# Two x tiles loaded apart, and gate/up begun on early weight halves: an encoder layer on one core

## The chip, the cores and the metric

The kernel runs on one core of a Trainium2 chip. The metric is the device time of one execution in microseconds, lower is better.

## What is computed

One layer of a bidirectional encoder, for a prompt of 256 tokens and a sample of 1024 (1280 in all, width 1024), float32 throughout:

```
mod = silu(c) @ w_ada + b_ada            # six rows of 1024 per sequence
u   = layer_norm(x) * (1 + sc1) + sh1
h   = u @ w_in                           # 1184 columns, then q, k, v of two head groups
mix = concat(rms(o_a), rms(o_m)) @ w_out
x   = layer_norm(alpha * x + g1 * mix)
u2  = layer_norm(x) * (1 + sc2) + sh2
f   = (silu(u2 @ w_gate) * (u2 @ w_up)) @ w_down
y   = layer_norm(alpha * x + g2 * f)
```

## The kernel before

Tokens go in ten tiles of 128 rows (NT = 10). Every float32 operand of a matmul is split into a high part in a reduced type and the low rest, and each product takes three matmuls (high by high, low by high, high by low; the helper `three`, lines 239 to 241). ACT makes high parts, DVE and POOL subtract to get low parts. The engines run side by side, each strictly in the order in which the program lists its instructions, and wait for each other by semaphores.

**Start** (`modulation` and `projections`). SP's queue loads tiles 0 and 1 of x (line 482), then the eight blocks of w_ada (1 MB each, line 276), then the tables and gains, then tile 2. DVE's list begins with `moments(0)`, `moments(1)`, `x_hat(0)`, `x_hat(1)`, `add_bias`, `columns` and the first low half of w_in; `moments(t)` waits for its tile of x. PE transposes `x_hat(0)` (line 565), multiplies the eight blocks of w_ada as they come (`multiply`, line 284), transposes the modulation row (line 289), transposes `x_hat(1)`, and then begins the input projection of tile 0, block by block of w_in (`h_first`). POOL's queue loads the w_in blocks into the places of w_ada blocks that have been multiplied (line 329); none goes out before six blocks are done. ACT takes the square roots for tiles 0 and 1, splits the first w_in block (line 301), and then makes u of tile 0 from the transposed x_hat (line 772, `u_t`), its high part, and the seven other blocks' high parts. DVE makes u's low part (line 1052) and the blocks' low parts (line 306).

**Output stage to gate/up** (`output`, `gate_up_parts`, `gate_up`). In the output stage each turn n multiplies tile n - 1 by w_out, normalises tile n - 2 (residual, `first_norm`, `second_norm` on DVE, `row_moments` on ACT), and transposes and modulates tile n - 3 (PE line 1794, ACT's `modulate` line 1862, DVE's `u_low` line 1953). Gate and up are one product of two-by-two blocks in seven multiplications per 128 columns f of the weights: product 1 is A11 B11, product 2 is A12 B21, and the others take sums of blocks: of the tokens (s1 to s4) and of the weights (t1, t2, t4 and B22 - B12). Even tiles give A11 and A12, odd tiles A21 and A22. Each product p is computed in two parts, for the first three tile pairs (part 0) and the last two (part 1). The products are multiplied in the order of `turns`: (1, part 0), (2, part 0), (1, part 1), (2, part 1), then 6, 5, 7, 4, 3. The transposes of tiles 8 and 9 stand between them: that of tile 8 after (1, part 0), that of tile 9 after (2, part 0).

POOL makes the sums of the token blocks for the first four tile pairs (lines 1680 to 1685; q counts them) and stores them in DRAM (line 1687); then come the low half of product 1's weights (line 2071), the weight sums of `w_sums` (lines 2080 to 2090: t1, t2, B22 - B12, t4), the low half of product 2's weights, and the sums of the last tile pair. SP reads the sums s2 and s1 back once all four are stored (line 2122). ACT's high half of product 1's weights stands behind `modulate(7)`, in turn NT; the high halves of products 6 and 5 stand in turn NT + 2, and DVE's low halves of the two too, ahead of the low parts of the sums s2 and s1 (line 2114).

Of the kernel before, what the change touches and what calls it, by code (L numbers as in the profile page):

```python
# [27 lines left out]
P = 128  # L28
# [216 lines left out]
def modulation(k, stage, block):  # L245
# [23 lines left out]

    k.lo_done, k.pieces = lo_done, len(pieces)  # L270
    k.ident_in, k.eps_ready = ident_in, k.sem("eps_ready")
# [71 lines left out]
def projections(k, stage, block):  # L343
# [136 lines left out]
    def _(sp):  # L480
        for t in range(2):
            sp.dma_start(xt[:, t, :], xrow(k, t)).then_inc(x_in[t], 16)
        k.load_w_ada(sp)
        sp.dma_start(tab[:, :, :], rows(k.i["rope"])).then_inc(tabs_in, 16)
        sp.dma_start(inv_n[:, :], k.i["inv_n"].partition_broadcast(P)).then_inc(tabs_in, 16)
# [8 lines left out]

        load_x(2)
        def store(dst, src, done):
# [1129 lines left out]
def output(k, block):  # L1626
# [45 lines left out]
    def _(pool):  # L1672
        flat = lambda x: x.rearrange("p j c -> p (j c)")
        a11, a12, a21, a22 = (flat(x) for x in (uf[0][:, 0:4, :], uf[0][:, 4:8, :], uf[1][:, 0:4, :], uf[1][:, 4:8, :]))
        s1, s2, s4, s3 = (made[:, m, :] for m in range(4))
        for q in range(NP - 1):
            pool.wait_ge(uf_ready, 2 * q + 2)
            if q >= 1:
                pool.wait_ge(k.sums_out, 16 * q)
            pool.tensor_tensor(s1, a21, a22, ALU.add).then_inc(k.sums_made, 1)  # L1680
            pool.wait_ge(k.sums_made, 4 * q + 1)
            pool.tensor_tensor(s2, s1, a11, ALU.subtract).then_inc(k.sums_made, 1)
            pool.tensor_tensor(s3, a11, a21, ALU.subtract).then_inc(k.sums_made, 1)
            pool.wait_ge(k.sums_made, 4 * q + 2)
            pool.tensor_tensor(s4, a12, s2, ALU.subtract).then_inc(k.sums_made, 1)
            pool.wait_ge(k.sums_made, 4 * q + 4)
            pool.dma_start(k.sum_rows[:, :, q, :], made[:, :, :]).then_inc(k.sums_out, 16)
        k.w_low(pool, 1, 0)
        k.w_sums(pool, 0)
        k.w_low(pool, 2, 0)  # L1690
        s1, s2, s3, s4 = (k.x_sum[f"s{m}"][:, NP - 1, :] for m in (1, 2, 3, 4))
# [12 lines left out]
    def _(sp):  # L1704
# [26 lines left out]
        for n in TURNS:  # L1731
# [7 lines left out]
            if n == NT + 1:  # L1739
                sp.wait_ge(mix_ready, NT)  # L1740
                sp.wait_ge(k.sums_out, 16 * (NP - 1))
                k.load_sums(sp, "s2")
                k.load_sums(sp, "s1")
            if 0 <= t < NT:
# [77 lines left out]
    def _(act):  # L1822
# [48 lines left out]
        for n in TURNS:  # L1871
            if n == NT + 1:

                act.wait_ge(mix_ready, NT)
                act.wait_ge(k.gu_in_b, 32)
                act.activation(k.w_op[2][0][:, :, :], k.raw_gu[:, 0, 4:8, :], ACT.Copy).then_inc(k.w_hi, 1)
            if n == NT + 2:
                k.copy_p1(act, 0, 0)
                k.w_high(act, 6, 0)
                k.w_high(act, 5, 0)  # L1880
                k.s_high(act, 6, 0)
                k.s_high(act, 5, 0)
            if n < NT:
                mix_hi(n)
            if 0 <= n - 2 < NT:
                row_moments(n - 2)
            if 0 <= n - 3 < NT:
                modulate(n - 3)
            for t in {0: [1], 1: [2, 3]}.get(n, [n + 2] if n + 2 < NT else []):
                k.squares(act, t)  # L1890
                group_root(t)
                if t < 3:
                    group_scale(t)
            if 3 <= n + 1 < NT:
                group_scale(n + 1)
            if n == NT:

                act.wait_ge(k.gu_in_a, 32)
                act.activation(k.w_op[1][0][:, :, :], k.raw_gu[:, 0, 0:4, :], ACT.Copy).then_inc(k.w_hi, 1)
            if 0 <= n - 2 < NT:  # L1900
                root(n - 2)

    @block.vector
    def _(dve):
# [60 lines left out]
        for n in TURNS[2:]:  # L1965
# [6 lines left out]
            if n < NT:  # L1972
                mix_lo(n)
            if 0 <= n - 2 < NT:
                first_norm(n - 2)
            if n == NT + 2:
                k.w_low(dve, 6, 0)
                k.w_low(dve, 5, 0)
                k.s_low(dve, 6, 0)
                k.s_low(dve, 5, 0)  # L1980
# [9 lines left out]
def feed_forward_memory(k):  # L1990
# [31 lines left out]
def w_split(f, p):  # L2022

    return 7 * f + W_ORDER.index(p) + 1


def gate_up_parts(k):
# [24 lines left out]
    def w_high(act, p, f):  # L2052
# [8 lines left out]
        else:  # L2061
            act.wait_ge(k.gu_prod, k.through(p, f - 1))
        act.activation(w_op[p][0][:, :, :], source[p], ACT.Copy).then_inc(k.w_hi, 1)  # L2063

    def w_low(eng, p, f):
# [3 lines left out]
        if p == 5:  # L2069
            eng.wait_ge(k.w_made, 4 * f + 2)  # L2070
        eng.tensor_tensor(w_op[p][1][:, :, :], source[p], w_op[p][0][:, :, :], ALU.subtract).then_inc(k.w_lo, 1)  # L2071

    def w_sums(pool, f):
        made = k.w_made
        pool.wait_ge(k.gu_in_a, 32 * (f + 1))
        if f == 0:
            pool.wait_ge(k.mix_ready, NT)
        else:
            pool.wait_ge(k.gu_prod, k.through(5, f - 1))
        pool.tensor_tensor(w_t[5][:, :, :], b12, b11, ALU.subtract).then_inc(made, 1)  # L2080
        pool.wait_ge(made, 4 * f + 1)
        pool.wait_ge(k.gu_in_b, 32 * (f + 1))
        if f >= 1:
            pool.wait_ge(k.w_lo, w_split(f - 1, 6))
# [3 lines left out]
        if f >= 1:  # L2088
            pool.wait_ge(k.gu_prod, k.through(4, f - 1))
        pool.tensor_tensor(w_t[4][:, :, :], b21, w_t[6][:, :, :], ALU.subtract).then_inc(made, 1)  # L2090
# [9 lines left out]
    def s_high(act, p, s):  # L2100
        a, b = SUBS[s]
        name = S_NAME[p]
        act.wait_ge(k.sums_in[name], 16)
        if s == 1 or p == 7:
            act.wait_ge(k.last_sums, S_MADE[name])
# [14 lines left out]

    def load_sums(sp, name):
        sp.dma_start(k.x_sum[name][:, 0:NP - 1, :], k.sum_rows[:, S_MADE[name] - 1, :, :]).then_inc(k.sums_in[name], 16)

    k.cols, k.out_of, k.w_high, k.w_low, k.w_sums, k.copy_p1 = cols, out_of, w_high, w_low, w_sums, copy_p1
    k.s_high, k.s_low, k.load_sums, k.load_raw = s_high, s_low, load_sums, load_raw


def gate_up(k, block):
# [37 lines left out]
    def _(sp):  # L2166
# [94 lines left out]
    def _(pe):  # L2261
# [38 lines left out]
        for turn in k.turns:  # L2300
            unit(*turn)
            if turn == (1, 0, 0):
                k.late_u_t[0]()
            if turn == (2, 0, 0):
                k.late_u_t[1]()
# [526 lines left out]
```

## Time and profile before

| | us |
|---|---|
| median of 3 runs | 1714.36 (1713.32 to 1715.95) |
| profiled execution, its own time | 1711.78 |
| its span, first to last instruction | 1710.0 |
| PE busy | 1614.0 (94%) |
| DVE busy | 1143.0 (67%) |
| ACT busy | 860.8 (50%) |
| POOL busy | 536.9 (31%) |
| mean granted TensorE clock | 0.978 |

Times in the trace count from the first instruction. A busy time is the time in which an engine executed; a wait in brackets is idle time of the engine just before the instruction, with what ended it.

### The profile page before, as it was taken

The page shows a single profiled execution, that of the slowest core. Times are in us where ns is not written, and L with a number is a line of the kernel's source. Part 1 is how long each engine was busy: PE and PEld are TensorE (multiplying, and loading weights), DVE is VectorE, ACT ScalarE, POOL GpSimd, SP SyncE. Part 2 cuts the span into 40 slices and gives each one's busy share as a digit, 9 for nine tenths or more (in the row PEclk, how much of TensorE's full clock was granted, in tenths as well). Part 3 has the DMA queues.
Part 4 walks back from the last instruction along what each step waited for, and adds up shares of the span by engine and source line. Part 5 has one row for each costly group of instructions (what it writes and reads, how often), then busy time and mean ns, then how long its engine had stood idle before and what let it go on. Part 6 is the DMA issues. An engine that isn't in the chain of part 4 may idle for free.

```text
span 1710.0 us, 24149 instructions
## 1 busy us (share of the span) xinstructions
PE 1614.0 (94%) x8925; PEld 1380.4 (81%) x8925; DVE 1143.0 (67%) x1549; ACT 860.8 (50%) x1473; POOL 536.9 (31%) x541
## 2 busy tenths in 40 slices
PE   4999967999999999999978999999999999999998
PEld 2999964666667777777768999999999998888886
DVE  3899986868867878657775554555455446554698
ACT  3566555757766767766654333333333334544330
POOL 1233345100221211001243564655565554031000
PEclk8999988999999999999989999999999999999999
DMA  9244468646553543153353534543454347855752
GB/s 363 88 120 138 125 183 237 179 129 178 149 116 104 137 109 94 55 177 138 124 169 126 160 117 133 160 138 116 141 160 141 118 151 282 313 170 179 232 193 93
DMA packets 175910, 266.38 MB, mean 156 GB/s; under 512 B 20760, under 2 KB 118552, under 8 KB 172208
## 3 DMA queue, kind: packets, MB, share of 16 engines
q1 hardware_dynamic: 150812, 171.00, 31.3%
q0 software_dynamic: 20016, 75.71, 15.4%
q10 hardware_dynamic: 4964, 18.11, 3.4%
q8 instruction: 72, 1.18, 0.3%
q14 instruction: 46, 0.38, 0.1%
HBM read 177.42 MB, written 86.87 MB: 155 GB/s over the span
## 4 chain that ended last, share of the span: by engine, by line
PE 73%; DVE 14%; ACT 5%; DMA 3%; issue 3%; SPq 1%; POOL 1%; ACTq 0%; DVEq 0%; POOLq 0%
PE pair L239 20%; PE pair L241 19%; PE pair L240 19%; PE pair L1397 4%; PE pair L1342 2%; PE pair L1343 2%; PE pair L1344 2%; DVE max_col L1537 2%; PE pair L1339 1%; PE pair L1340 1%; DMA w_ada_first<-in_w_ada 1%; DVE qk L1000 1%; DVE latents L992 1%; ACT p_f L1473 1%; PE pair L1424 1%
## 5 line engine op out<-in xcount | busy, mean ns | idle before, releaser
L239 PE MATMUL pair<-x_s_hi,gate_up_hi 128*128 128x384 f32 (+1 forms) x704 | 218.2, 310 | 5.2 <-issue 5.2
L241 PE MATMUL pair<-x_s_hi,gate_up_lo 128*128 128x384 f32 (+1 forms) x704 | 218.1, 310 | 0.0
L240 PE MATMUL pair<-x_s_lo,gate_up_hi 128*128 128x384 f32 (+1 forms) x704 | 218.0, 310 | 0.0
L1473 ACT ACTIVATE p_f<-pair 128x1024 f32<-128x1024 f32 (+1 forms) x144 | 140.8, 978 | 132.3 <-PE pair L1344 61.4
L1529 DVE TENSOR_TENSOR p_lo<-p_f,p_hi 128x1024 fp32r<-128x1024 f32 (+1 forms) x144 | 167.2, 1162 | 42.5 <-ACT p_hi L1477 42.0
L1537 DVE TENSOR_REDUCE max_col<-pair 128x1 f32<-128x1024 f32 x128 | 155.6, 1220 | 42.5 <-PE pair L1397 42.4
L2071 DVE TENSOR_TENSOR gate_up_lo<-gate_up_raw,gate_up_hi 128x512 fp32r<-128x512 f32 x86 | 98.5, 1147 | 84.9 <-ACT gate_up_hi L2063 84.7
L239 PE MATMUL pair<-down_hi,hidden_hi 128*128 128x512 f32 x385 | 150.1, 390 | 2.0 <-DVE hidden_a L2411 1.4
L240 PE MATMUL pair<-down_lo,hidden_hi 128*128 128x512 f32 x385 | 149.8, 389 | 0.0
L241 PE MATMUL pair<-down_hi,hidden_lo 128*128 128x512 f32 x385 | 149.8, 389 | 0.0
L1477 ACT ACTIVATE p_hi<-p_f 128x1024 fp32r<-128x1024 f32 (+1 forms) x144 | 145.8, 1013 | 4.6
L239 PEld LDWEIGHTS pair<-x_s_hi,gate_up_hi 128*128 128x128 f32 x704 | 134.0, 190 | 5.8 <-issue 5.8
L240 PEld LDWEIGHTS pair<-x_s_lo,gate_up_hi 128*128 128x128 f32 x704 | 134.2, 191 | 0.0
L241 PEld LDWEIGHTS pair<-x_s_hi,gate_up_lo 128*128 128x128 f32 x704 | 134.1, 190 | 0.0
L239 PE MATMUL pair<-x_even_hi,gate_up_hi 128*128 128x384 f32 (+1 forms) x352 | 110.1, 313 | 8.5 <-POOL gate_up_lo L2071 8.5
L239 PE MATMUL pair<-p_hi,v_hi 128*65 128x512 f32 (+1 forms) x288 | 111.7, 388 | 2.1 <-DVE p_lo L1529 1.3
L241 PE MATMUL pair<-x_even_hi,gate_up_lo 128*128 128x384 f32 (+1 forms) x352 | 110.0, 313 | 0.0
L240 PE MATMUL pair<-x_even_lo,gate_up_hi 128*128 128x384 f32 (+1 forms) x352 | 109.9, 312 | 0.0
L240 PE MATMUL pair<-p_lo,v_hi 128*65 128x512 f32 (+1 forms) x288 | 109.7, 381 | 0.0
L241 PE MATMUL pair<-p_hi,v_lo 128*65 128x512 f32 (+1 forms) x288 | 109.7, 381 | 0.0
L2536 DVE TENSOR_TENSOR hidden_lo<-hidden_f,hidden_hi 128x640 fp32r<-128x640 f32 x77 | 68.7, 892 | 54.7 <-ACT down_hi L2531 54.3
L1397 PE MATMUL pair<-k_a,q_a 128*128 128x512 f32 (+3 forms) x288 | 93.0, 406 | 9.1 <-DVE max_col L1537 7.7
(331 smaller groups left out, 4087.3 us busy)
## 6 DMA issues: line engine op xcount, KB each, us to landing
w_ada_late<-in_w_ada ACTq DMA_DIRECT2D x16, 1024.0 KB, 5.3
hidden_f<-hidden_sums_rows SPq DMA_DIRECT2D x44, 320.0 KB, 3.1
hidden_rows<-hidden_a SPq DMA_DIRECT2D x39, 320.0 KB, 2.4
gate_up_raw<-in_w_gate SPq DMA_DIRECT2D x44, 256.0 KB, 3.7
gate_up_raw<-in_w_up SPq DMA_DIRECT2D x44, 256.0 KB, 4.2
down_blocks<-in_w_down SPq DMA_DIRECT2D x44, 256.0 KB, 4.4
down_sums_rows<-down_blocks POOLq DMA_DIRECT2D x22, 512.0 KB, 3.9
down_f<-down_sums_rows SPq DMA_DIRECT2D x44, 256.0 KB, 3.5
```

The source lines that it names most:

```text
L239: pe.matmul(out, a[0], b[0], start=start, stop=False, skip_group_check=onto)
L240: pe.matmul(out, a[0], b[1], start=False, stop=False, skip_group_check=onto)
L241: return pe.matmul(out, a[1], b[0], start=False, stop=stop, skip_group_check=onto)
L1342: pe.matmul(dst, ks[0][n][0:DM + 1, kk], qs[0][s][0:DM + 1, q], start=True, stop=False)
L1343: pe.matmul(dst, ks[1][n][0:DM, kk], qs[0][s][0:DM, q], start=False, stop=False)
L1397: mm = pe.matmul(dst, qs[0][s][0:w, q], ks[0][n][0:w, key], start=True, stop=True)
L1473: act.activation(pf[:, c % PS, 0:w], src, ACT.Exp, scale=scale).then_inc(e_done, 1)
L1477: act.activation(ph[0][:, c % PS, 0:w], pf[:, c % PS, 0:w], ACT.Copy).then_inc(p_hi, 1)
L1529: dve.tensor_tensor(ph[1][:, c % PS, 0:w], pf[:, c % PS, 0:w], ph[0][:, c % PS, 0:w], ALU.subtract).then_inc(p_lo, 1)
L1537: dve.reduce_max(mcol[:, NTP + i:NTP + i + 1], a_pair(m)[:, :, :].rearrange("p a b -> p (a b)"), AX.X).then_inc(a_free, 1)
L2071: eng.tensor_tensor(w_op[p][1][:, :, :], source[p], w_op[p][0][:, :, :], ALU.subtract).then_inc(k.w_lo, 1)
L2536: dve.tensor_tensor(k.h_op[m][1][:, :], k.h_raw[m][:, :], k.h_op[m][0][:, :], ALU.subtract)
```

## The change

At the start, SP loads tile 0, the eight w_ada blocks, and then tile 1. It then waits until six w_in blocks have been split and x_hat(0) is made, and loads tile 2, and behind it tables and gains. Nothing is changed on the other engines there.

In the output stage POOL, in the turn of the fourth tile pair, first makes the low half of product 1's weights, t1 (into a place of its own) and t2; the low half of product 2's weights follows after the second of the pair's four sums. The two other weight sums come after the pair's sums are stored. ACT's high half of product 1's weights moves ahead of `modulate(7)`, and its high halves of products 6 and 5 move a turn earlier, ahead of `row_moments(9)`. DVE's low halves of the two move a turn earlier too, ahead of `first_norm(9)`. SP reads s2 and s1 back in two parts, three tile pairs as soon as the output projection is through, and the fourth once it is stored, with a semaphore of its own, for which the high parts of the second parts wait as well. PE's transposes of tile 9 move from behind (2, part 0) to behind (1, part 1). SP's load of s4 waits for the low half of product 5's weights as well, since t1's new place lies in it.

```diff
     @block.sync
     def _(sp):
-        for t in range(2):
-            sp.dma_start(xt[:, t, :], xrow(k, t)).then_inc(x_in[t], 16)
+        sp.dma_start(xt[:, 0, :], xrow(k, 0)).then_inc(x_in[0], 16)
         k.load_w_ada(sp)
+        sp.dma_start(xt[:, 1, :], xrow(k, 1)).then_inc(x_in[1], 16)
+        sp.wait_ge(k.hi_done, KT - 2)
+        sp.wait_ge(xhat_ready, 1)
+        sp.dma_start(xt[:, 0, :], xrow(k, 2)).then_inc(x_in[0], 16)
         sp.dma_start(tab[:, :, :], rows(k.i["rope"])).then_inc(tabs_in, 16)
...
-        load_x(2)
...
         for q in range(NP - 1):
+            if q == NP - 2:
+                k.w_low(pool, 1, 0)
+                k.w_first_sums(pool)
             pool.wait_ge(uf_ready, 2 * q + 2)
...
             pool.tensor_tensor(s2, s1, a11, ALU.subtract).then_inc(k.sums_made, 1)
+            if q == NP - 2:
+                k.w_low(pool, 2, 0)
             pool.tensor_tensor(s3, a11, a21, ALU.subtract).then_inc(k.sums_made, 1)
...
-        k.w_low(pool, 1, 0)
-        k.w_sums(pool, 0)
-        k.w_low(pool, 2, 0)
+        k.w_other_sums(pool)
...
                 sp.wait_ge(mix_ready, NT)
+                sp.wait_ge(k.sums_out, 16 * (NP - 2))
+                k.load_sums(sp, "s2", 0, NP - 2)
+                k.load_sums(sp, "s1", 0, NP - 2)
                 sp.wait_ge(k.sums_out, 16 * (NP - 1))
-                k.load_sums(sp, "s2")
-                k.load_sums(sp, "s1")
+                k.load_sums(sp, "s2", NP - 2, NP - 1)
+                k.load_sums(sp, "s1", NP - 2, NP - 1)
...
                 act.activation(k.w_op[2][0][:, :, :], k.raw_gu[:, 0, 4:8, :], ACT.Copy).then_inc(k.w_hi, 1)
+                k.w_high(act, 6, 0)
+                k.w_high(act, 5, 0)
             if n == NT + 2:
                 k.copy_p1(act, 0, 0)
-                k.w_high(act, 6, 0)
-                k.w_high(act, 5, 0)
...
+            if n == NT:
+                act.wait_ge(k.gu_in_a, 32)
+                act.activation(k.w_op[1][0][:, :, :], k.raw_gu[:, 0, 0:4, :], ACT.Copy).then_inc(k.w_hi, 1)
             if 0 <= n - 3 < NT:
                 modulate(n - 3)
...
+            if n == NT + 1:
+                k.w_low(dve, 6, 0)
+                k.w_low(dve, 5, 0)
             if 0 <= n - 2 < NT:
                 first_norm(n - 2)
             if n == NT + 2:
-                k.w_low(dve, 6, 0)
-                k.w_low(dve, 5, 0)
...
+    def w_first_sums(pool):
+        made = k.w_made
+        pool.wait_ge(k.gu_in_a, 32)
+        pool.tensor_tensor(w_t5_first[:, :, :], b12, b11, ALU.subtract).then_inc(made, 1)
+        pool.wait_ge(made, 1)
+        pool.wait_ge(k.gu_in_b, 32)
+        pool.tensor_tensor(w_t[6][:, :, :], b22, w_t5_first[:, :, :], ALU.subtract).then_inc(made, 1)
+
+    def w_other_sums(pool):
+        made = k.w_made
+        pool.tensor_tensor(b12, b22, b12, ALU.subtract).then_inc(made, 1)
+        pool.wait_ge(made, 2)
+        pool.wait_ge(k.mix_ready, NT)
+        pool.tensor_tensor(w_t[4][:, :, :], b21, w_t[6][:, :, :], ALU.subtract).then_inc(made, 1)
...
         sp.wait_ge(k.last_sums, 4)
+        sp.wait_ge(k.w_lo, w_split(0, 5))
         k.load_sums(sp, "s4")
...
-            if turn == (2, 0, 0):
+            if turn == (1, 0, 1):
                 k.late_u_t[1]()
```

## Rows read from the trace of the kernel before

**Rows 1.** The page, first part: busy time of PE, share of the span, instructions

```profile
PE 1614.0 (94%) x8925; PEld 1380.4 (81%) x8925; DVE 1143.0 (67%) x1549; ACT 860.8 (50%) x1473; POOL 536.9 (31%) x541
```

**Rows 2.** The chain of waits, first 80 us: start us, us, what

```profile
7.30 20.64 DMA w_ada_first<-in_w_ada
27.99 1.98 PE pair L284 x8
...
32.76 2.91 ACT u_t L772 x8
...
38.07 0.69 PE pair L239
...
52.95 0.52 ACT h L684
```

**Rows 3.** Timeline of DVE, start: start us, us, instruction, count, idle before it

```profile
8.32 1.37 DVE L933 BATCH_NORM_STATS2 x_stats<-x_tile 128x6 f32<-128x512 f32 x2
...
10.30 0.81 DVE L957 TENSOR_SCALAR x_hat<-x_tile,x_mean_var,x_std 128x1024 f32<-128x1024 f32 x1
```

**Rows 4.** Timeline of PE, 11 to 31 us

```profile
11.26 1.94 PE L565 MATMUL pair<-ident,x_hat 128*128 128x128 f32 x8 [11.26 <-DVE x_hat L957]
13.13 3.45 PE L284 MATMUL pair<-w_ada_first,silu_c 128*32 128x512 f32 x24
17.89 1.06 PE L284 MATMUL pair<-w_ada_first,silu_c 128*32 128x512 f32 x8 [1.31 <-DMA w_ada_first<-in_w_ada]
```

**Rows 5.** Timeline of PE, from the output projection into gate/up

```profile
872.98 0.69 PE L239 MATMUL pair<-x_even_hi,gate_up_hi 128*128 128x384 f32 x1 [6.02 <-POOL gate_up_lo L2071]
...
876.99 1.59 PE L1794 MATMUL pair<-ident,x_hat_c 128*128 128x128 f32 x8
881.10 0.44 PE L239 MATMUL pair<-x_even_hi,gate_up_hi 128*128 128x384 f32 x1 [2.52 <-POOL gate_up_lo L2071]
...
884.84 1.12 PE L1794 MATMUL pair<-ident,x_hat_c 128*128 128x128 f32 x8
```

**Rows 6.** Timeline of POOL, the same stretch

```profile
864.54 1.28 POOL L1680 TENSOR_TENSOR x_sums<-u_f_odd 128x512 f32<-128x512 f32 x1 [17.48 <-ACT u_f_odd L1862]
...
871.58 1.35 POOL L2071 TENSOR_TENSOR gate_up_lo<-gate_up_raw,gate_up_hi 128x512 fp32r<-128x512 f32 x1
...
879.79 1.26 POOL L2071 TENSOR_TENSOR gate_up_lo<-gate_up_raw,gate_up_hi 128x512 fp32r<-128x512 f32 x1
```

**Rows 7.** DMA issues at 7.8, 24.3 and 45.4 us: count, KB each, us to landing

```profile
rope_tables<-in_rope SPq DMA_DIRECT2D x1, 384.0 KB, 21.4
...
w_ada_first<-in_w_in POOLq DMA_DIRECT2D x1, 592.0 KB, 6.6
...
w_ada_first<-in_w_ukv POOLq DMA_DIRECT2D x1, 512.0 KB, 4.1
```

**Rows 8.** Timeline of ACT and DVE, splits of w_in

```profile
30.93 1.19 ACT L301 ACTIVATE w_in_hi<-w_ada_first 128x1184 fp32r<-128x1184 f32 x1 [20.68 <-DMA w_ada_first<-in_w_in]
...
37.93 6.59 DVE L306 TENSOR_TENSOR w_in_lo<-w_ada_first,w_in_hi 128x1184 fp32r<-128x1184 f32 x5
```

**Rows 9.** Busy time by stretch: span, PE, PEld, DVE, ACT, POOL, clock, DMA, GB/s

```profile
13.20:17.00 3.80, 3.38 (x25) 0.70 (x24) 0.00 (x0) 0.00 (x0) 0.00 (x0) 1.00 1.00 420
...
25.00:30.00 5.00, 3.87 (x16) 0.40 (x16) 0.00 (x0) 0.00 (x0) 1.42 (x3) 0.50 1.07 353
```

**Rows 10.** DMA issues at 856.9 us: count, KB each, us to landing

```profile
gate_up_raw<-in_w_up SPq DMA_DIRECT2D x1, 256.0 KB, 4.8
```

**Rows 11.** Timeline of DVE, the same stretch and a little later

```profile
872.01 3.23 DVE L1943 SCALAR_TENSOR_TENSOR y<-y,row_stats_c,ln_gain_bias 128x1024 f32<-128x1024 f32 x1 [1.54 <-ACT row_squares_c L1844]
...
882.64 1.22 DVE L1953 TENSOR_TENSOR x_even_lo<-u_f_even,x_even_hi 128x1024 fp32r<-128x1024 f32 x1 [3.47 <-ACT x_even_hi L1866]
...
905.41 1.60 DVE L2071 TENSOR_TENSOR gate_up_lo<-gate_up_raw,gate_up_hi 128x512 fp32r<-128x512 f32 x1
```

**Rows 12.** Timeline of ACT, modulate of tile 9

```profile
886.87 2.88 ACT L1862 ACTIVATE u_f_odd<-pair,mod_mid_t 128x128 f32<-128x128 f32 x8
```

More of the change, by code:

```diff
@@ L268, in modulation @@
     AHEAD = KT - 2
-    k.lo_done, k.pieces = lo_done, len(pieces)
+    k.hi_done, k.lo_done, k.pieces = hi_done, lo_done, len(pieces)
     k.ident_in, k.eps_ready = ident_in, k.sem("eps_ready")
@@ L1895, in _ @@
                 group_scale(n + 1)
-            if n == NT:
-                act.wait_ge(k.gu_in_a, 32)
-                act.activation(k.w_op[1][0][:, :, :], k.raw_gu[:, 0, 0:4, :], ACT.Copy).then_inc(k.w_hi, 1)
             if 0 <= n - 2 < NT:
@@ L2010, in feed_forward_memory @@
     k.sums_in = {name: k.sem(f"x_sums_in_{name}") for name in ("s2", "s1", "s3", "s4")}
+    k.fourth_in = {name: k.sem(f"x_sums_fourth_in_{name}") for name in ("s2", "s1")}
     k.gu_prod, k.p1_copied = k.sem("gu_products"), k.sem("p1_copied")
@@ L2032, in gate_up_parts @@
     w_op, raw, w_t = k.w_op, k.raw_gu, k.w_t
+    w_t5_first = k.at(138, "gate_up_t1_first", [P, 4, P])
     b11, b12, b21, b22 = raw[:, 0, 0:4, :], raw[:, 1, 0:4, :], raw[:, 0, 4:8, :], raw[:, 1, 4:8, :]
@@ L2062, in w_high @@
             act.wait_ge(k.gu_prod, k.through(p, f - 1))
-        act.activation(w_op[p][0][:, :, :], source[p], ACT.Copy).then_inc(k.w_hi, 1)
+        src = w_t5_first[:, :, :] if (p, f) == (5, 0) else source[p]
+        act.activation(w_op[p][0][:, :, :], src, ACT.Copy).then_inc(k.w_hi, 1)
     def w_low(eng, p, f):
@@ L2070, in w_low @@
             eng.wait_ge(k.w_made, 4 * f + 2)
-        eng.tensor_tensor(w_op[p][1][:, :, :], source[p], w_op[p][0][:, :, :], ALU.subtract).then_inc(k.w_lo, 1)
+        src = w_t5_first[:, :, :] if (p, f) == (5, 0) else source[p]
+        eng.tensor_tensor(w_op[p][1][:, :, :], src, w_op[p][0][:, :, :], ALU.subtract).then_inc(k.w_lo, 1)
+    def w_first_sums(pool):
[11 more added lines that the diff above has]
+        pool.tensor_tensor(w_t[4][:, :, :], b21, w_t[6][:, :, :], ALU.subtract).then_inc(made, 1)
     def w_sums(pool, f):
@@ L2075, in w_sums @@
         pool.wait_ge(k.gu_in_a, 32 * (f + 1))
[L2076 to L2079, printed above, removed]
+        pool.wait_ge(k.gu_prod, k.through(5, f - 1))
         pool.tensor_tensor(w_t[5][:, :, :], b12, b11, ALU.subtract).then_inc(made, 1)
@@ L2082, in w_sums @@
         pool.wait_ge(k.gu_in_b, 32 * (f + 1))
-        if f >= 1:
-            pool.wait_ge(k.w_lo, w_split(f - 1, 6))
+        pool.wait_ge(k.w_lo, w_split(f - 1, 6))
         pool.tensor_tensor(w_t[6][:, :, :], b22, w_t[5][:, :, :], ALU.subtract).then_inc(made, 1)
@@ L2087, in w_sums @@
         pool.wait_ge(made, 4 * f + 2)
-        if f >= 1:
-            pool.wait_ge(k.gu_prod, k.through(4, f - 1))
+        pool.wait_ge(k.gu_prod, k.through(4, f - 1))
         pool.tensor_tensor(w_t[4][:, :, :], b21, w_t[6][:, :, :], ALU.subtract).then_inc(made, 1)
@@ L2103, in s_high @@
         act.wait_ge(k.sums_in[name], 16)
+        if s == 1 and p in (6, 5):
+            act.wait_ge(k.fourth_in[name], 16)
         if s == 1 or p == 7:
@@ L2119, in load_raw, with load_sums @@
             sp.dma_start(raw[:, m, js, :], rows(k.i[name][0])[:, js, f * P:(f + 1) * P]).then_inc(k.gu_in_b if half else k.gu_in_a, 16)
-    def load_sums(sp, name):
-        sp.dma_start(k.x_sum[name][:, 0:NP - 1, :], k.sum_rows[:, S_MADE[name] - 1, :, :]).then_inc(k.sums_in[name], 16)
+    def load_sums(sp, name, lo=0, hi=NP - 1):
+        done = k.sums_in[name] if lo == 0 else k.fourth_in[name]
+        sp.dma_start(k.x_sum[name][:, lo:hi, :], k.sum_rows[:, S_MADE[name] - 1, lo:hi, :]).then_inc(done, 16)
     k.cols, k.out_of, k.w_high, k.w_low, k.w_sums, k.copy_p1 = cols, out_of, w_high, w_low, w_sums, copy_p1
+    k.w_first_sums, k.w_other_sums = w_first_sums, w_other_sums
     k.s_high, k.s_low, k.load_sums, k.load_raw = s_high, s_low, load_sums, load_raw
```

## The prediction

> **What bounds the kernel now.** I read the page first: PE is busy for 94% of the span [rows 1], so a wait that delays PE is not made up later, and a change is worth what it takes from or adds to PE's idle stretches. The chain of waits of the first 80 us comes next [rows 2]. It runs through the eight w_ada transfers, the last of which is in at 7.30 + 20.64 = 27.94 us; then PE's last group on it (end 29.97), the modulation columns, ACT's u_t from 32.76, and the first projection matmul at 38.07. So until 28 us DMA sets the pace; afterwards it is a chain through DVE, ACT and PE. DVE's timeline of that stretch shows the order that matters most here [rows 3]: the statistics of tile 1 at 8.32 (those of tile 0 are the lines before), and only then x_hat of tile 0, at 10.30. PE's timeline shows the transposes of that x_hat at 11.26 and the w_ada matmuls behind them, 24 without a break from 13.13, then single groups of eight that wait for DMA [rows 4]. For the second place I read PE's timeline between output projection and gate/up: it waits 6.02 us for POOL's first low half and 2.52 us for the second [rows 5], and POOL's timeline tells why: the low half at 871.58 stands behind four block sums that started at 864.54, and the second, at 879.79, behind four weight sums [rows 6].
>
> **Part 1, the x loads.** The diff moves the load of tile 1 behind the eight w_ada loads of SP's queue, and changes nothing on DVE or PE. Before, tile 1 was there for its statistics at 8.32 [rows 3]. The tables' load, issued right behind w_ada in that queue, took 21.4 us and was in at 29.2 [rows 7], so the queue serves its loads in order. The bytes up to and including tile 1 are the same nine MB as those that are in at 27.94 now, so tile 1 lands at about 27.9. What is queued behind the waiting statistics on DVE is x_hat of tile 0; behind that on PE stand the transposes and all w_ada matmuls; behind those POOL's w_in loads (issued only once the sixth w_ada block is multiplied).
>
> Step by step. Statistics of tile 1 to the end of x_hat of tile 0 took 8.32 to 11.11, 2.8 us; ACT, which stood in between, will have been done, so I take 2.7, and x_hat ends at 30.6. PE begins 0.15 later and needs 13.13 - 11.26 = 1.87 for the transposes: 32.6 [rows 3, 4]. The matmuls no longer wait for DMA: three blocks without a break took 3.45 [rows 4], so eight take 9.2 and end at 41.8. Before, they ended at 29.97. That is **+11.8 us**. By the isolated group at full clock (1.06) eight would take 8.5, by a group at half clock (about 1.98, [rows 2]) 15.8; I take the row without breaks, which is the nearest, and keep both ends (-0.7, +6.6).
>
> Then a new thing is late. The sixth block is done at 41.8 - 2 x 1.15 = 39.5, and the first w_in piece is issued about then. The same load took 6.6 us with w_ada still moving, and a similar one (512 KB) 4.1 us late in the stage [rows 7]; DMA has nothing else to move at 39.5, so I take 4.1, and it is in at 43.6 to 43.9. ACT's split of it (1.19, [rows 8]) stands ahead of u_t in ACT's order and ends at 45.1. Without it u_t would begin at 41.8 + (32.76 - 29.97) = 44.6 [rows 2], so it costs 0.5 more; between 0 and 3. **Front: +12.3.**
>
> The rest hangs on u_t as before. The other seven pieces follow at full bandwidth, 592 KB each, at the 420 GB/s of the w_ada stretch [rows 9] 1.4 us apart, and the last is in near 55; DVE needs 6.59 / 5 = 1.32 for each low half [rows 8], so the eighth is split near 60, before PE, which took 52.95 - 38.07 = 14.9 us for eight pieces [rows 2], 1.9 each, needs it (50.4 + 7 x 1.9 = 64). SP now stands at six split pieces before it loads tile 2, the tables and the gains; behind it are tile 3 and all stores of the stage. Six are split near 54.5, tile 2 is in near 59, as DVE comes free for its statistics, and the tables some 3 us later; they are first read two turns on. I cost these at nothing; the cover is DVE's low halves, and without it a load of tile 2 that is late by some microseconds would show one for one. Dropping tile 1's 512 KB from ahead of w_ada brings the last block in 1.25 us earlier at those 420 GB/s, which is worth nothing while PE has not begun.
>
> **Part 2, gate/up.** POOL now does the first low half, t1 (to a place of its own) and t2 ahead of the fourth block's sums, and the second low half in their middle. ACT's high half, which the first waits for, moves ahead of modulate of tile 7, but its second load is in only at 856.88 + 4.8 = 861.7 [rows 10], so that modulate, and all block sums with it, start some 0.7 later. The first low half ends near 863.7, before PE is through the projection at 867.0: the wait of **6.0 us goes**, and those 12 matmuls, at half clock until now, run at the clock of the projection (2.1 instead of the 4.0 between 872.98 and 876.99 [rows 5]). POOL then needs twice 1.35 for t1 and t2, by the row of its low half [rows 6], so the fourth sums start near 866.5 instead of 864.54, and the second low half, after two of them (1.5 each, an estimate from the 7.0 us that four and their store's issue fill now), ends near 870.8 instead of 881.05. PE is through with the second product's first part near 873.
>
> What is late next is the product (1, second part), which waits for the low half of tile 8, and that is late by DVE's order: first_norm of tile 9 stands ahead of it, and the change puts two more low halves (t2, t1) ahead of that. Beside POOL's work DVE's passes with two inputs from SBUF are slow: the normalisation of tile 9 took 3.23 us at 872.01 [rows 11]. POOL stays at it until 878 in the new order too. DVE's residual of tile 9 ends at 872.01 - 1.54 = 870.5 now and 0.7 later then, 871.2. With the two low halves at 1.3 each, somewhat under the 1.60 of one that ran beside POOL's work [rows 11], first_norm begins near 873.8. With its statistics it took from 872.01 to 882.64 - 3.47 = 879.17, 7.2 us, so it ends near 881.0, and tile 8's low half near 882.2, against 883.86 now [rows 11]: 1.7 us are won there, of 8.5. PE has then stood for 9 us, so the product runs at half clock (4.0 x 256 / 384 columns = 2.6), and the last transposes, now behind this product, take 1.6 as at 876.99 and end near 886.4 against 885.96 [rows 5]. ACT's modulate of tile 9 follows at once: 886.5 against 886.87 now [rows 12], where it stood behind the two high sums, which moved ahead thanks to the sums read back in two parts. All that follows (last sums on POOL, their splits, PE's products of them) hangs on that modulate. **Gate/up: -0.4**, between +1.5 (POOL and DVE in each other's way for longer) and -8.5 (both waits gone, nothing in their place). The read-backs in two parts (SP has nothing else to do then) and the new wait ahead of the fourth sum's load, for a low half that is made long before, lie beside this work: nothing.
>
> The Trainium skill (SBUF, section Who interferes with whom) says that a DVE instruction with two SBUF inputs and a GpSimd instruction that reads SBUF block each other for a whole instruction. By that, each of the two moved low halves could wait for a whole POOL pass, and 1.5 us more for the two, the gain of 0.4 would be a loss of about 1.1.
>
> **Sum.** +12.3 - 0.4 = +11.9. The profiled execution took 1711.8 (span 1710.0), 2.6 below the median 1714.4; its own sum is 1723.7, and against the median **1726.3 us**.
>
> **Rivals.** (A) The forecast. (B) The multiplications run at half clock: for, the clock was granted at half from 25 us on, when PE was little used [rows 9], and here PE has done nothing for 30 us; against, it was at full in 13.2 to 17 after 11 us of nothing [rows 9]. Eight blocks take 15.8, and the time is 1726.3 + 6.6 = 1732.9. The Trainium skill (TensorE: Matmul & The Clock Gate, section What's actually happening) has the half clock as the state after idleness and full clock as what activity brings; by that, some of the blocks, not all, are slow. (C) Gate/up wins all: DVE does not slow, tile 8's low half is there when PE asks. -8.5 instead of -0.4: 1714.4 + 12.3 - 8.5 = 1718.2. For it, the waits named are on POOL; against, tile 8's low half stands behind first_norm now, and did at 882.64 with POOL nearly done. (D) **Not slower:** tile 1 lands early, out of queue order. It decides at 29.97 - 2.7 - 0.15 - 1.87 - 9.2 = 16.0: a tile that is in by 16 us delays nothing, and w_ada ends 1.25 earlier. Then 1714.4 - 1.25 - 0.4 = 1712.7, and with C's gain 1704.6. Against it: the tables' 21.4 us [rows 7]. That the change doesn't do what it says can only concern gate/up: no gain there, 1726.7, inside A.
>
> **Chances.** A 0.71, B 0.10, C 0.12, D 0.07. A alone spans 1722 to 1729 (the matmuls -0.7, w_in's landing +2.5, gate/up -3 to +1.5). To hold 8 in 10 the range goes to C and B: **1718 to 1733**. A measurement of this kernel tells some 0.2% (3.4 us) from no change: faster by more 0.03 (D with C's gain), within it 0.06 (the rest of D, and the lower edge of C), slower by more 0.91.
>
> **What would show it.** In the new profile: statistics of tile 1 at 28, not 8; x_hat of tile 0 and the first PE instruction near 31; w_ada matmuls in one run of 9 us up to 42; the first w_in split near 44; the first projection matmul near 50 instead of 38. At gate/up: no wait of PE at its start, a single one of about 9 us before the second part of the first product, released by DVE, and the last modulate within 2 us of where it was, measured from the end of the projection. The forecast is wrong if the first PE instruction still stands at 11 us, or if the 12 us are gone again by the first attention stage.

## The result, and the profile after

The changed kernel takes **1723.26 us** (median of 6 runs, 1721.75 to 1727.73), the kernel before 1713.84 in the runs beside it (6 runs, 1710.72 to 1715.95): a ratio of **1.0062 [1.0046, 1.0078]**, 9.4 us slower. Forecast were 11.9 us and 1726.3, in a range of 1718 to 1733. The traced spans differ by 10.4 us (1710.0 and 1720.4).

The first line of the page, and the chain of waits of the first 80 us, kernel after; they answer to [rows 1, 2]. PE's busy time has not grown (1610.2 us against 1614.0), so the whole difference is PE waiting.

```profile
PE 1610.2 (94%) x8925; PEld 1380.9 (80%) x8925; DVE 1144.0 (66%) x1549; ACT 860.8 (50%) x1473; POOL 537.4 (31%) x541
...
7.14 20.60 DMA x_tile<-in_x_prompt
...
38.79 4.02 DMA w_ada_first<-in_w_in
```

The head of the chain was a w_ada block, and is now tile 1 of x: issued at 7.14, in at 27.74. A new link has come in as well, the first w_in piece (4.02 us from 38.79). The timelines of the four engines say how one leads to the other. DVE, kernel after, answering to [rows 3]:

```profile
6.57 1.42 DVE L935 BATCH_NORM_STATS2 x_stats<-x_tile 128x6 f32<-128x512 f32 x2 [6.57 <-DMA x_tile<-in_x_prompt]
...
27.76 1.42 DVE L935 BATCH_NORM_STATS2 x_stats<-x_tile 128x6 f32<-128x512 f32 x2 [19.52 <-DMA x_tile<-in_x_prompt]
...
29.50 0.81 DVE L959 TENSOR_SCALAR x_hat<-x_tile,x_mean_var,x_std 128x1024 f32<-128x1024 f32 x1
...
42.34 0.17 DVE L948 TENSOR_SCALAR mod_in_t<-pair 128x8 f32<-128x8 f32 x1
```

DVE stands for 19.52 us in front of tile 1's statistics, and x_hat of tile 0, whose input has long been there, comes only at 29.50. The last line ends the modulation columns, at 42.51. PE's timeline, answering to [rows 4], has its first instruction at 30.46 (11.26 before), and all 64 w_ada matmuls in one piece:

```profile
30.46 1.94 PE L567 MATMUL pair<-ident,x_hat 128*128 128x128 f32 x8 [30.46 <-DVE x_hat L959]
32.33 7.82 PE L284 MATMUL pair<-w_ada_first,silu_c 128*32 128x512 f32 x64
...
49.22 0.69 PE L239 MATMUL pair<-w_in_hi,u_hi 128*128 128x384 f32 x1 [1.24 <-DVE u_lo L1054]
```

ACT, answering to [rows 8]: the split of the first w_in piece ends at 44.02, and u_t follows on it without a break, where [rows 8] had it done before u_t could begin.

```profile
42.83 1.19 ACT L301 ACTIVATE w_in_hi<-w_ada_first 128x1184 fp32r<-128x1184 f32 x1 [13.08 <-DMA w_ada_first<-in_w_in]
43.93 2.89 ACT L774 ACTIVATE u_t<-pair,mod_in_t 128x128 f32<-128x128 f32 x8
```

The first projection matmul stands at 49.22 instead of 38.07 [rows 2], 11.15 us later, and the first copy of h at 63.64 instead of 51.86 [rows 2 has the last of the three parts], 11.8 later.

For gate/up I count from the end of the output projection, which is at 866.97 in the trace before and at 881.17 after. POOL's timeline from there, kernel after, answering to [rows 6]; low halves of products 1 and 2, and the last of the weight sums:

```profile
876.29 1.78 POOL L2085 TENSOR_TENSOR gate_up_lo<-gate_up_raw,gate_up_hi 128x512 fp32r<-128x512 f32 x1 [15.03 <-ACT gate_up_hi L1899]
...
884.03 1.27 POOL L2085 TENSOR_TENSOR gate_up_lo<-gate_up_raw,gate_up_hi 128x512 fp32r<-128x512 f32 x1
...
891.07 2.24 POOL L2100 TENSOR_TENSOR gate_up_t<-gate_up_raw,gate_up_t 128x512 f32<-128x512 f32 x1
```

PE's timeline of the same stretch, answering to [rows 5]:

```profile
885.36 0.45 PE L239 MATMUL pair<-x_even_hi,gate_up_hi 128*128 128x384 f32 x1 [1.21 <-POOL gate_up_lo L2085]
...
895.08 0.55 PE L239 MATMUL pair<-x_even_hi,gate_up_hi 128*128 128x256 f32 x1 [7.34 <-issue]
```

DVE's, answering to [rows 11]; first_norm of tile 8 (its first pass and the end of its statistics), the two low halves that moved ahead, first_norm of tile 9, and the low half of tile 8:

```profile
874.10 1.28 DVE L1952 SCALAR_TENSOR_TENSOR y<-y,row_stats_c,ln_gain_bias 128x1024 f32<-128x1024 f32 x1 [1.54 <-ACT row_squares_c L1853]
...
878.40 0.21 DVE L1930 BATCH_NORM_AGGREGATE mean_var_c<-stats_c 128x2 f32<-128x12 f32 x1
...
885.41 1.70 DVE L2085 TENSOR_TENSOR gate_up_lo<-gate_up_t,gate_up_hi 128x512 fp32r<-128x512 f32 x1
887.20 1.59 DVE L2085 TENSOR_TENSOR gate_up_lo<-gate_up_t_first,gate_up_hi 128x512 fp32r<-128x512 f32 x1
888.71 1.27 DVE L1952 SCALAR_TENSOR_TENSOR y<-y,row_stats_c,ln_gain_bias 128x1024 f32<-128x1024 f32 x1
...
890.22 1.97 DVE L1955 SCALAR_TENSOR_TENSOR y<-y,std_c,ln_gain_bias 128x1024 f32<-128x1024 f32 x1
...
893.80 1.17 DVE L1962 TENSOR_TENSOR x_even_lo<-u_f_even,x_even_hi 128x1024 fp32r<-128x1024 f32 x1
```

ACT's, answering to [rows 12]:

```profile
899.73 2.91 ACT L1871 ACTIVATE u_f_odd<-pair,mod_mid_t 128x128 f32<-128x128 f32 x8 [2.39 <-PE pair L1803]
```

The first low half is made before PE is through the projection, so the wait of 6.02 us is gone and that of 2.52 is 1.21. In their place stands one of 7.34 at 895.08, which ends when DVE's low half of tile 8 does (894.97; the label "issue" names no releaser, and the times show it). Tile 9's modulate, on which the rest of the stage hangs, begins 18.56 us after the end of the projection; before it was 19.90.

### The profile page after: what moved, and what is told of

The parts are those of the page before. It is cut to its first block, busy times and chain, and to the rows that moved or that the text cites. A ratio compares the mean times of both kernels' runs of the same rounds, so it can differ in the third digit from the quotient of the medians.

```text
span 1720.4 us, 24153 instructions
## 1 busy us (share of the span) xinstructions
PE 1610.2 (94%) x8925; PEld 1380.9 (80%) x8925; DVE 1144.0 (66%) x1549; ACT 860.8 (50%) x1473; POOL 537.4 (31%) x541
## 3 DMA queue, kind: packets, MB, share of 16 engines
q0 software_dynamic: 20016, 75.71, 15.2%
## 4 chain that ended last, share of the span: by engine, by line
PE 74%; DVE 14%; ACT 5%; issue 3%; DMA 3%; SPq 1%; ACTq 0%; DVEq 0%
PE pair L239 20%; PE pair L241 20%; PE pair L240 20%; PE pair L1399 3%; PE pair L1344 2%; PE pair L1345 2%; PE pair L1346 2%; DVE max_col L1539 2%; PE pair L1341 1%; PE pair L1342 1%; DMA x_tile<-in_x_prompt 1%; DVE latents L994 1%; DVE qk L1002 1%; ACT p_f L1475 1%; PE pair L1426 1%
```

## The experiments

Ten kernels were run. "Before" beside them was 1713.87 (27 runs) for e1, e2, e3 and g1, 1713.61 (26) for d3, d6, e4 and g3, and 1713.64 (17) for c1 and c2.

**e1: the x loads alone, on the kernel before.** The edit is the first hunk of the change and `load_x(2)`, and nothing at gate/up.

> The kernel before with the x loads of the change alone. Theory: DVE's statistics of tile 1 hold up x_hat of tile 0, and with it the w_ada matmuls, at the full price: first projection matmul at 49.2 instead of 38.07 us, first copy of h 11.7 later, and a total some 11.8 above the kernel before, 1725.6. Rival: the 2.3 us by which the first attention scores came still later (13.6 against 11.9) belong to the moved loads as well; then 1728. Rival: part of the loss belongs to gate/up, then under 1722.

Measured 1724.56, ratio 1.0066 [1.0054, 1.0079], +10.7 us. PE's timeline of e1:

```profile
32.52 9.09 PE L284 MATMUL pair<-w_ada_first,silu_c 128*32 128x512 f32 x64
...
50.76 0.69 PE L239 MATMUL pair<-w_in_hi,u_hi 128*128 128x384 f32 x1 [1.23 <-DVE u_lo L1054]
```

The loss is the x loads', all of it. The first projection matmul came 1.5 us later than I wrote, since w_ada took 9.09 us here instead of 7.82; the next section shows how.

**e2: the kernel after, with the x loads as before.**

> The changed kernel with the x loads put back as before. Theory from the two traces: modulate of tile 9 comes 18.6 us after the output projection's end instead of 19.9 (-1.3), and the products behind it gain another 2.5 because TensorE is granted full clock in two stretches that ran at half: total 3.9 below the kernel before, 1710. Rival (the forecast of this study): -0.4, 1713.4. Rival: the granted clock is chance; then the gain of the stretch is 1.3 in some traces and 3.9 in others, about 1712.

Measured 1712.51, ratio 0.9992 [0.9983, 1.0001], -1.4 us: a small gain, at the edge of what is told from none, and not the 3.9 of the two traces. It agrees with the difference of the changed kernel and e1 (1723.26 - 1724.56 = -1.3) and with the 1.34 us by which the modulate of tile 9 came nearer to the projection. The two parts add: 10.7 - 1.4 = 9.3, against 9.4.

**e3: the loads of the change, with DVE's list in the order in which things arrive.**

```diff
         moments(0)
-        moments(1)
...
         x_hat(0)
-        x_hat(1)
         k.add_bias(dve)
         columns()
+        moments(1)
         k.split_lo(dve, 0)
+        x_hat(1)
```

(and ACT's root for tile 1 moves behind the first w_in split.)

> The changed kernel with its load order kept, but with DVE making x_hat of tile 0, the modulation row and its columns before the statistics of tile 1, and ACT taking the root of tile 1 behind the first w_in split. Theory: the order on DVE alone was the price; first PE instruction back near 11 us, w_ada matmuls end near 28.7, first projection matmul near 37.5 (0.5 before the kernel before), total 1713.8 - 0.5 - 3.9 = 1709.4. Rival: tile 1 landing at 27.8 or the loads held back behind six splits cost some microseconds by themselves; then the first projection matmul is past 40 and the total past 1712.

Measured 1712.48, ratio 0.9989 [0.998, 0.9998]. PE's timeline in e3:

```profile
11.09 1.94 PE L567 MATMUL pair<-ident,x_hat 128*128 128x128 f32 x8 [11.09 <-DVE x_hat L959]
...
38.56 0.69 PE L239 MATMUL pair<-w_in_hi,u_hi 128*128 128x384 f32 x1 [1.23 <-DVE u_lo L1055]
```

ACT's timeline in e3:

```profile
33.08 0.29 ACT L677 ACTIVATE x_std<-x_mean_var,eps 128x1 f32<-128x1 f32 x1 [2.45 <-DVE x_mean_var L937]
33.28 2.88 ACT L775 ACTIVATE u_t<-pair,mod_in_t 128x128 f32<-128x128 f32 x8
```

With the same loads, and two calls of DVE and one of ACT moved, the loss is gone. It was the order of the lists, not the traffic. The 1709.4 that I wrote did not come: it counted 3.9 us for gate/up, where e2 shows 1.4, and 0.5 for the front, where the runs show nothing. The modulation columns are 1.3 us earlier now (mod_chunk at 28.74, 30.06 before), but that is not turned into time: ACT stands 2.45 us in front of tile 1's root, and u_t begins at 33.28 against 32.76 [rows 2]. c2, below, takes that up.

**d3 and d6: how the price grows with the place of tile 1 in the queue.** The kernel before, with tile 1 loaded behind three and behind six of the eight w_ada blocks:

```diff
-        for t in range(2):
-            sp.dma_start(xt[:, t, :], xrow(k, t)).then_inc(x_in[t], 16)
-        k.load_w_ada(sp)
+        sp.dma_start(xt[:, 0, :], xrow(k, 0)).then_inc(x_in[0], 16)
+        k.load_w_ada(sp, 0, 3)
+        sp.dma_start(xt[:, 1, :], xrow(k, 1)).then_inc(x_in[1], 16)
+        k.load_w_ada(sp, 3, KT)
```

> The kernel before with tile 1 loaded behind three w_ada blocks, nothing else. Theory: it lands where the third block landed, at 15.4 us, and a tile that is in by 16 to 17 us delays nothing: PE's first instruction near 18, the w_ada matmuls still end with the last block at 30, first projection matmul at 38.1 to 38.8, total as the kernel before within 1 us. Rival: any delay of the first x_hat is paid one for one; then 7 us later.

> The kernel before with tile 1 loaded behind six w_ada blocks. Theory: it lands at 22.9, x_hat ends at 25.6, the matmuls run from 27.6 for 7.8 to 9.2 us without a break and end at 35.4 to 36.8 instead of 29.9; first projection matmul at 43.5 to 45, total 5.5 to 7 above the kernel before. Rival: the loads held back behind six w_in splits, which this run does not have, made the loss; then within 1 us of the kernel before.

| | tile 1's statistics | w_ada multiplied | first projection matmul | time against before |
|---|---|---|---|---|
| before | 8.32 | 29.97 | 38.07 | |
| d3 | 15.60 | 29.26 | 41.57 | +3.6, 1.0023 [1.0012, 1.0033] |
| d6 | 22.98 | 35.54 | 44.56 | +6.3, 1.0036 [1.0021, 1.005] |
| after | 27.76 | 40.15 | 49.22 | +9.4, 1.0062 [1.0046, 1.0078] |

d6 came out as written. **d3 did not**: its w_ada is multiplied even sooner than before, which should have cost nothing, and it lost 3.6 us. POOL's timeline in d3 has the issue of the w_in loads:

```profile
27.82 2.12 POOL L329 DMA_DIRECT2D w_ada_first<-in_w_in  x4 [25.61 <-PE pair L284]
```

ACT's timeline in d3, the split of the first piece and u_t:

```profile
35.19 1.19 ACT L301 ACTIVATE w_in_hi<-w_ada_first 128x1184 fp32r<-128x1184 f32 x1 [17.60 <-DMA w_ada_first<-in_w_in]
36.29 2.88 ACT L773 ACTIVATE u_t<-pair,mod_in_t 128x128 f32<-128x128 f32 x8
```

PE's timeline in d3:

```profile
20.17 9.09 PE L284 MATMUL pair<-w_ada_first,silu_c 128*32 128x512 f32 x64
```

POOL's w_in loads go out when the sixth w_ada block is multiplied, at 27.82; in the kernel before that is 24.30 (the piece in at 30.93, [rows 8], is issued there). So the piece is split at 35.19 instead of 30.93 (3.5 us of that are the later issue, the rest a longer load), u_t waits for it in ACT's list, and begins 3.5 us later (32.76 in [rows 2]); these 3.5 us are those of the first projection matmul. Multiplying w_ada as it arrives does two things: it shortens what is left at the end, and it frees places for w_in early. A late start loses the second at once, even where the end is kept.

**e4: do the held back tables cost anything?** The kernel before, with both x tiles first, and SP waiting as in the change for six w_in splits ahead of tile 2, tables and gains.

> The kernel before with tiles 0 and 1 loaded first as before, but tile 2, tables and gains held back until six w_in blocks are split. Theory: nothing waits for them, and the w_in pieces come in earlier (in the run with tile 0 first, 1.5 us apart): first projection matmul at 38 as before, total 0 to 1 below the kernel before. Rival: tile 2 comes late for DVE's statistics, and each us of it is paid: up to 3 above.

Measured 1713.42, ratio 0.9995 [0.9986, 1.0004]; first projection matmul at 38.04. They cost nothing that the runs can tell.

**g1: the two low halves back behind first_norm(9)**, on e2.

```diff
-            if n == NT + 1:
-                k.w_low(dve, 6, 0)
-                k.w_low(dve, 5, 0)
             if 0 <= n - 2 < NT:
                 first_norm(n - 2)
             if n == NT + 2:
+                k.w_low(dve, 6, 0)
+                k.w_low(dve, 5, 0)
```

> Gate/up part alone (x loads as before), with DVE's low halves of products 6 and 5 put back behind the normalisation of tile 9. Theory: the two passes, 1.70 and 1.59 us beside POOL's work, stood ahead of the low half of tile 8; it comes 3 us earlier, the second part of product 1 and the modulate of tile 9 2 to 3 us earlier, total 2 to 3 below the run with the gate/up part alone. Rival: the passes then stand ahead of the low parts of the sums, or POOL's sums hold modulate of tile 8 anyway (it waits for them until 888 in the changed kernel): same as the run with the gate/up part alone, within 1 us.

Measured 1713.12, ratio 0.9998 [0.9989, 1.0006]. DVE in g1 (end of the projection at 870.87):

```profile
876.71 1.99 DVE L1950 SCALAR_TENSOR_TENSOR y<-y,row_stats_c,ln_gain_bias 128x1024 f32<-128x1024 f32 x1 [1.55 <-ACT row_squares_c L1851]
...
878.93 3.50 DVE L1953 SCALAR_TENSOR_TENSOR y<-y,std_c,ln_gain_bias 128x1024 f32<-128x1024 f32 x1
...
886.05 0.68 DVE L2082 TENSOR_TENSOR gate_up_lo<-gate_up_t,gate_up_hi 128x512 fp32r<-128x512 f32 x1
```

The rival written down with it has the time right, but not the reason: ACT has tile 8's high part ready at 881.72, and DVE's low half of it starts only at 884.05, behind first_norm. Taking the low halves out of the way lets first_norm begin 1.7 us sooner, counted from the end of the projection (5.8 instead of 7.5), but its two passes now stand beside POOL's sums, of blocks and then of weights, and take 1.99 and 3.50 us instead of 1.27 and 1.97; the low halves themselves, done later, take 0.68 and 0.69 instead of 1.70 and 1.59. In these traces whatever DVE has in its list until POOL is through pays.

**g3: tile 9 sooner**, on g1: DVE's `second_norm(9)` ahead of `u_low(8)`, and PE's transposes of tile 9 back behind (2, part 0).

> Gate/up part alone, low halves of products 6 and 5 behind the normalisation of tile 9 as in the run before this, and in addition x_hat of tile 9 made ahead of the low half of tile 8, and PE's transposes of tile 9 put back behind the first part of product 2. Theory: x_hat of tile 9 is there 14.6 us after the end of the output projection, the transposes no longer wait for the second part of product 1, ACT's modulate of tile 9 starts when the two high sums are done, at 16.8 instead of 18.4 us, and everything behind it 1.5 earlier: total 1.5 below the run with the gate/up part alone, 1711. Rival: the granted clock takes it back; the start of the second part of product 6 is 1.5 earlier, but the total is the same within 1 us.

Measured 1712.91, ratio 0.999 [0.998, 0.9999]. The modulate of tile 9 begins at 888.44, 17.2 us after the projection's end, 1.3 sooner than in the changed kernel; the time is that of e2 within what is measured (1712.51). Each of the two ratios is known to some 1.6 us to either side, so a gain of 1 us is not ruled out. Half of the 1.3 is gone one step on. POOL in g3:

```profile
891.42 1.96 POOL L1697 TENSOR_TENSOR x_s_f<-u_f_odd 128x512 f32<-128x512 f32 x1 [9.31 <-ACT u_f_odd L1869]
```

This first sum of the last pair now stands beside DVE's low parts of the other sums and takes 1.96 us (1.29 in the changed kernel), and the second part of product 6 begins 27.65 us after the projection, against 28.28.

**c1: e3's front with g3's gate/up. c2: c1, and nothing of tile 0 behind tile 1.**

```diff
         columns()
-        moments(1)
         k.split_lo(dve, 0)
-        x_hat(1)
+        moments(1)
...
             if n == 0:
+                x_hat(1)
                 for m in range(1, KT):
                     k.split_lo(dve, m)
```

(likewise ACT's root of tile 1 goes behind u's high part, and PE's transposes of tile 1 behind the second block of the first projection.)

> The kernel after, with tile 0's x_hat ahead of tile 1's statistics (as in e3) and with tile 9's order (as in g3). Theory (the two edits are in different stages and PE's waits add): first PE instruction at 11, first projection matmul at 38.6, modulate of tile 9 begins 17.3 us after the end of the projection, time 0 to 1 us below e3 and g3, ratio to the kernel before 0.998 to 0.9995. Rival (the last products set the end of the stage, so that modulate of tile 9 is worth nothing, and tile 1's late statistics take what the front wins): the same as before within 0.1%.

> As c1, and nothing of tile 0 waits for tile 1 any more: DVE takes tile 1's statistics behind the first low half of w_in and x_hat of tile 1 behind u's low part, ACT takes its root behind u's high part, and PE transposes it behind the second block of the input projection. Theory (in e3 the 1.25 us by which w_ada ends earlier were lost to the root and the transposes of tile 1, which stood ahead of tile 0's u): u_t begins near 31.6, first projection matmul near 36.9 instead of 38.6, and the time 1 to 1.7 us below c1. Rival (the w_in pieces set the pace of the first tile's projection, or the low halves, which begin 1 us later by tile 1's x_hat): first projection matmul earlier, but the first h copy no earlier than in c1 (within 0.4), time as c1.

c1: 1711.35, ratio 0.9984 [0.9975, 0.9992]. c2: **1708.26, ratio 0.997 [0.9958, 0.9982]**, 5.4 us faster than the kernel before and 15.0 faster than the changed one, with the loads of the change and g3's gate/up order in it. PE in c2:

```profile
35.97 0.69 PE L239 MATMUL pair<-w_in_hi,u_hi 128*128 128x384 f32 x1 [6.14 <-DVE u_lo L1058]
...
41.78 1.03 PE L567 MATMUL pair<-ident,x_hat 128*128 128x128 f32 x8
```

Its first projection matmul is 2.1 us ahead of c1's (38.10), earlier than I wrote, but the first copy of h only 0.6 (51.40 and 51.98). 1.0 of the rest are the transposes of tile 1, which lie inside that stretch here and ahead of it in c1. Windows of 2 us in c2 (columns as in [rows 9]) show what became of the remaining 0.5:

```profile
38.00:40.00 2.00, 2.00 (x7) 1.95 (x7) 2.00 (x3) 2.00 (x3) 0.62 (x2) 0.50 1.02 403
40.00:42.00 2.00, 2.00 (x10) 1.92 (x9) 2.00 (x3) 2.00 (x3) 0.00 (x0) 0.65 1.02 392
42.00:44.00 2.00, 2.00 (x16) 2.00 (x15) 2.00 (x3) 1.93 (x6) 0.00 (x0) 1.00 1.00 373
```

The same in c1:

```profile
40.00:42.00 2.00, 2.00 (x8) 1.95 (x7) 2.00 (x3) 2.00 (x3) 0.00 (x0) 0.50 0.98 381
42.00:44.00 2.00, 2.00 (x13) 2.00 (x12) 2.00 (x2) 2.00 (x3) 0.00 (x0) 0.97 0.58 176
```

The projection begins at the half clock in both, and full clock comes within a microsecond of the same time; so c2, which begins 2.1 us earlier, does more of it at the half clock. That the time is 3.1 us below c1 and not 0.6 is not explained by this. The two intervals meet, and the way from the first copy of h to the first key by query product of attention takes 208.5 us in c2's trace and 211.3 in c1's, but also 209.0 before and 211.1 in g1, which up to there is the same program as the kernel before. How much of the 3.1 is c2's I leave open.

## Why the prediction was right, and where its sizes were off

**The mechanism of the front was right.** Tile 1 landed at 27.74 (27.9 forecast), x_hat of tile 0 ended at 30.31 (30.6), and PE's multiplications began at 32.33 (32.6). e3 shows that DVE's order was the cause.

**"Eight take 9.2" was mis-sized**, and so was its bound: 7.82, where I gave 8.5 as the least. PE's weight loads show the pace: each matmul has its own, and they come in fours (the first line holds two fours). Kernel after:

```profile
32.33 0.20 PEld L284 LDWEIGHTS pair<-w_ada_first,silu_c 128*32 128x32 f32 x8 [0.33 <-issue]
33.19 0.20 PEld L284 LDWEIGHTS pair<-w_ada_first,silu_c 128*32 128x32 f32 x4 [0.66 <-issue]
33.98 0.12 PEld L284 LDWEIGHTS pair<-w_ada_first,silu_c 128*32 128x32 f32 x4 [0.59 <-issue]
34.41 0.12 PEld L284 LDWEIGHTS pair<-w_ada_first,silu_c 128*32 128x32 f32 x4 [0.31 <-issue]
```

The same in e1, from the fifth line on:

```profile
35.94 0.20 PEld L284 LDWEIGHTS pair<-w_ada_first,silu_c 128*32 128x32 f32 x4 [0.66 <-issue]
36.72 0.12 PEld L284 LDWEIGHTS pair<-w_ada_first,silu_c 128*32 128x32 f32 x4 [0.58 <-issue]
37.15 0.12 PEld L284 LDWEIGHTS pair<-w_ada_first,silu_c 128*32 128x32 f32 x4 [0.31 <-issue]
```

Fours come 0.86 or 0.79 apart at first and 0.43 apart later. In the changed kernel two are slow, in e1 five (from 32.52 on), and then all are at twice the pace; hence 7.82 and 9.09. What decides between two and five is not shown. Sixteen at the quick pace, the last with its tail, take 15 x 0.43 + 0.6 = 7.0: that was the floor. The row of 3.45 held slow fours and a short wait for DMA, and eight times the isolated 1.06 counts the tail of a group eight times. Kernel before, the same row by its weight loads:

```profile
13.13 0.20 PEld L284 LDWEIGHTS pair<-w_ada_first,silu_c 128*32 128x32 f32 x8 [0.33 <-issue]
13.99 0.20 PEld L284 LDWEIGHTS pair<-w_ada_first,silu_c 128*32 128x32 f32 x4 [0.66 <-issue]
14.69 0.12 PEld L284 LDWEIGHTS pair<-w_ada_first,silu_c 128*32 128x32 f32 x4 [0.51 <-issue]
15.41 0.26 PEld L284 LDWEIGHTS pair<-w_ada_first,silu_c 128*32 128x32 f32 x8 [0.60 <-DMA w_ada_first<-in_w_ada]
```

So what I held against rival B, that the clock was at full from 13.2 to 17 [rows 9], does not hold: the window reads 1.00, but the first fours in it are slow. B as I priced it (all at half) falls; slow fours cost 0.8 us above the floor in the changed kernel and 2.1 in e1. The Trainium skill (TensorE: Matmul & The Clock Gate, What's actually happening) says that activity brings the full clock. The pace of the fours agrees, some slow and not all; the granted clock of the same windows reads 1.00 throughout and does not show it.

**The late w_in piece cost 1.4, not 0.5.** Its load took 4.02 us (4.1 forecast), but the multiplications ended sooner (40.15), and the modulation columns, which u_t followed at once before, were done at 42.51; u_t began at 43.93. The price moved from one term to the other. Costing the held back loads at nothing was right: in the trace DVE waits 1.20 us for tile 2, PE's transposes of it wait for nothing, and e4 finds no cost. Together the front's delay was 11.15 at the first projection matmul and 11.8 at the first copy of h, where 12.3 were forecast; e1's runs give 10.7 for the whole. The microsecond between the copy of h and the total was not traced to a place.

**Rival D's threshold was wrong.** "A tile that is in by 16 us delays nothing" counted the multiplications only. d3 has it there at 15.60 and loses 3.6 us, by the w_in loads in POOL's queue, which I had named and priced only for the case at hand.

**Gate/up was right in sign and kind, mis-sized by 1 us**: -1.4 for the -0.4 of the sum. The runs alone hardly tell the two apart, but the trace does: tile 8's low half ends 13.8 us after the projection, where 15.2 were forecast. The first wait went, the second shrank, and one before the second part of product 1 came, 7.34 us (9 forecast), by DVE's list. The step that failed is "7.2 us for first_norm, and 1.3 for each of the two low halves ahead of it". The 7.2 held POOL's interference already. Measured are 3.4 us for the low halves (885.41 to 888.79) and 5.2 for first_norm with its statistics (888.71 to 893.89), 8.5 together instead of 9.8. Where its passes are not slowed, first_norm with its statistics takes 4.5 us (tile 8, 874.10 to 878.61), and the two low halves take 1.5 (g1). So POOL's part was 2.7 us of the 7.2 before and is 2.5 of the 8.5 now, and I charged 3.8: part of the same interference twice. The first pass of first_norm was quick (1.27), largely between POOL's block sums and its weight sums, the second, beside the weight sums, less so (1.97). The Trainium skill (SBUF — State Buffer, Who interferes with whom) has a DVE pass with two inputs in SBUF, the on-chip buffer, and a POOL instruction that reads it contend. The traces agree in kind (0.68 us for a low half without POOL, 1.70 beside it). That it would turn the gain into a loss of 1.1 did not happen; by g1 the price is moved along DVE's list, not added. Rival C falls with the new wait.

**In total**, 10.7 - 1.4 against 12.3 - 0.4: of the 2.5 us by which the forecast was too high, about 1.6 lie in the front and 1 at gate/up. The upper end of A was added up wrongly as well: 1726.3 + 2.5 + 1.5 is 1730.3, not 1729.

## What to carry to other kernels

An engine's list is a queue too: when a load is moved later, look first at what stands in the list behind the instruction that waits for it, and move that instruction along with the load; here two calls of DVE and one of ACT were worth 11 us. Early work on early data has a second use, freeing the places for the next loads; d3 lost this although the first work itself ended no later. When two engines hinder each other, a measured duration holds the hindrance already: ask who will stand in the crowded stretch after the change, and charge it once.

## What the runs showed of the hardware that I had not expected

The granted clock in the records does not always show the pace. In the changed kernel's w_ada matmuls the windows of the profile read 1.00 from 30.4 us on, while the first fours of the same form go at half the pace of the later ones (above). A window from 9 to 30 us reads 1.00 too, and PE has no instruction in it.

The same 24 matmuls after the same wait can come at either clock. The second parts of products 6 and 5 begin after 3.57 us of waiting in both traces; before they took 5.43 us at 0.50, after 2.96 at 1.00. Windows of the kernel before (columns as in [rows 9]):

```profile
896.50:902.00 5.50, 5.43 (x24) 5.20 (x24) 1.98 (x3) 2.50 (x4) 0.00 (x0) 0.50 0.47 177
```

And of the kernel after:

```profile
909.40:912.40 3.00, 2.96 (x24) 2.93 (x24) 1.39 (x2) 1.25 (x3) 0.00 (x0) 1.00 0.87 325
```

By the two traces alone gate/up would have gained 3.8 us, from the end of the projection to the span's end; 2.5 of it is this one stretch, and the runs confirm only 1.4. Likewise the way from the first key by query product of attention to the first scores took between 14.8 and 17.8 us in twelve traces, in none of which it was changed. One trace against one other tells a few microseconds in this kernel only where the chain behind them is seen.
